# Unused identity products ahead of the compressed scores of prompt attention

## The chip, the cores and the metric

The kernel runs on one core of a Trainium2 chip. The metric is device time in microseconds of one launch. The kernel before took 3366.2 us (median of three runs, 3365.84 to 3368.9).

## The reference

One inference step of a two-layer decoder for a prompt of 1024 tokens and a sample group of 8 x 8 tokens that share weights. Layer 0 is an attention and convolution mixer, layer 1 a pooling mixer; each is followed by a SwiGLU feed-forward part. The change lies in the prompt's attention, which for 8 tiles of 128 queries and 2 key-value groups of 4 heads each computes three branches:

```
s_c = einsum('bqgrd,bngd->bqgrn', qi, kc) * scale      # 32 compressed keys
p_c = _masked_softmax(s_c, m_c, (-1,))
o_c = einsum('bqgrn,bngd->bqgrd', p_c, vc)
imp = sum(p_c over the 4 heads), summed over pairs      # importance of 64-key blocks
idx = top_k(imp + forced blocks, 8)                     # selected blocks
o_s = softmax attention over the selected blocks
o_w = softmax attention over the last 512 keys
return gt[..., 0:1] * o_c + gt[..., 1:2] * o_s + gt[..., 2:3] * o_w
```

## The kernel before, in words

All arithmetic is 32 bit. A large matrix product is made of three products of a high and a low part (`WH`, `WL`, `XH`, `XL`). Weights stream through a ring of three tiles, split into the two parts on POOL. The five engines run programs of their own, written out by hand, and meet at semaphores; each program is executed in the order in which it is written.

The prompt's attention runs from 538.7 us to about 1220 us. It goes through 16 head groups `m`, one for each pair of query tile `i = m // 2` and key-value group `g = m % 2`. Group `m` has one step for each block of 128 keys: up to 5 in the window branch and then `i + 1` in the selected branch, 132 steps in all. In a step, PE writes the scores of four heads to one PSUM bank with three or four products of 512 columns (`scores`, L820 to L825), ACT takes the exponential (L1134), and PE multiplies the result with the values (`values`, L836, eight records of 65 columns). PE issues the scores of step n + 1 ahead of the values of step n.

Between the scores of one step and the values of the one before stand the units (`unit`, L771). They prepare group `m + 1` while group `m` runs: the compressed scores (`cmp`, twelve products of 32 columns, L783 to L785), eight score rows whose maximum DVE takes (L805), the turned probabilities (`turn`, L788), the turned maxima and block choices (`rows`, L795), and for group `m` itself the compressed values (`cmpv`, L791). `out` (L799) turns a finished tile. Units alternate between two pairs of PSUM banks, and a unit waits until DVE or ACT has read the unit two places earlier (L778). For group 0 the units run ahead of the first step, after PE has waited for the end of the convolution's norm (`ln_ve`, L845). The list `between` (L370 on) spreads units evenly over the steps of a group: `cmpv` comes with the first step, and the next group's `cmp` with the same step or one of the next.

`IDR` is the 128 x 128 identity, kept for adding masks (L824). `QH` holds the high part of the queries, both groups in its 128 partitions, four heads by 1092 columns in its free dimension.

Of the kernel before, what the change touches and what calls it, by code (L numbers as in the profile page):

```python
# [35 lines left out]
HD, G, R = 64, 2, 4  # L36
# [18 lines left out]
TAKEN = -3.0e38  # L55
W_HIST = 512
MR = 18
PH = 15
PUP = PH + NP_TOK
PUS = PH + SS  # L60
PUW = PUP + SB * PUS
# [40 lines left out]
def build(nc, xT, wst, params, consts, att_c, smp_c, cosT, sinT, pe_t, cw_k, cw_v, hist_c, hist_p, invc,  # L102
# [4 lines left out]
    def place(name, shape, dt, at):  # L107
        return nc.alloc_sbuf_tensor_at(name, shape, dt, offset=at)

    def size(*dims):  # L110
        n = 4
        for d in dims:
            n *= d
        return -(-n // 32) * 32
# [67 lines left out]
    QH = place("QH", [P, R, TP], F32R, r_xh)  # L182
# [32 lines left out]
    def ffn_t(name, shape, dt=F32):  # L215
# [16 lines left out]
    SUM = place("SUM", [P, 2, PUW], F32, s_at)  # L232
    POUT = place("POUT", [P, KT, 9, PH], F32, s_at + size(2, PUW))
    INV = place("INV", [P, 4, 16], F32, s_at + size(2, PUW) + size(KT, 9, PH))
    assert s_at + size(2, PUW) + size(KT, 9, PH) + 256 <= end

    SQC = place("SQC", [P, CT, CH], F32, pb_at)
    MX = place("MX", [P, R, MR], F32, pb_at + size(CT, CH))
    CAUSR, FARR, IDR = [place(name, [P, P], F32R, pb_at + size(CT, CH) + size(R * MR) + n * size(P))
                        for n, name in enumerate(("CAUSR", "FARR", "IDR"))]  # L240
    PT = place("PT", [P, 4, R * P], F32, pb_at + size(2, 1056))
    assert size(CT, CH) + size(R * MR) + 3 * size(P) <= size(2, 1056) and size(1024) <= size(CT, CH)
    RSC = place("RSC", [P, NCH, CH], F32, r_t + 3 * size(TP))
# [3 lines left out]
    with ctx:  # L247
        PS = ctx.enter_context(nc.psum_tensor("PS", [P, 8, 512], F32))
# [83 lines left out]
        def key_blocks(i, kind):  # L332
            return range(max(0, i - 4), i + 1) if kind == WINDOW else range(i + 1)
# [27 lines left out]
        def taken(item):  # L361

            u = unit_of[item]
            return sum(a == by_act[u] for a in by_act[:u + 1])

        def unit_banks(item):
            return 2 * (unit_of[item] % 2)

        HALF = [slice(0, HD), slice(HD, P)]
        AT_ROWS = [HD, 0]  # L370
        STACK = [slice(0, HD + MR), slice(0, P)]

# [156 lines left out]
        def _(pe):  # L529
# [162 lines left out]
            for gi in range(4):  # L692
# [12 lines left out]
                for bb, g, rows, feat, q, at in pairs():  # L705
                    mm = pe.matmul(PS[rows, 5, 0:NB], q, KCT[feat, NB * (1 + 2 * gi + bb):NB * (2 + 2 * gi + bb)],
                                   start=True, stop=True)
# [6 lines left out]
                for bb, g, rows, feat, q, at in pairs():  # L714
                    for h in range(2):
                        pe.matmul(PS[rows, 2 + h, :], q, KVP[b2][feat, 8 * bb + 4 * h:8 * bb + 4 * h + 4, 0, :],
                                  start=True, stop=True)
# [53 lines left out]
            def unit(item):  # L771

                kind, m = item[0], item[1]
                i, g = (m // G, m % G) if kind != "out" else (m, 0)
                u, b = unit_of[item], unit_banks(item)
                tile_q = slice(i * P, (i + 1) * P)
                if u >= 2:
                    pe.wait_ge(a_act if by_act[u - 2] else a_dve, taken(flow[u - 2]))  # L778
                if kind == "cmp":
                    for r in range(R):  # L780
                        qh, ql = QH[HALF[g], r, tile_q], QLM[g][HALF[g], r, tile_q]
                        out = PS[:, b, r * NB:(r + 1) * NB]
                        pe.matmul(out, qh, KCH[HALF[g], :], start=True, stop=False)  # L783
                        pe.matmul(out, ql, KCH[HALF[g], :], start=False, stop=False)
                        mm = pe.matmul(out, qh, KCL[HALF[g], :], start=False, stop=True)  # L785
                elif kind == "turn":
                    pe.wait_ge(p_cpc, m + 1)
                    mm = pe.transpose(PS[:, b, 0:P], ST[:, 0:P], ident)  # L788
                elif kind == "cmpv":
                    pe.wait_ge(a_act, taken(("turn", m)))  # L790
                    mm = pe.matmul(PS[:, b, 0:R * HD], PTC[:, :], VBD[:, g, :], start=True, stop=True)  # L791
                elif kind == "rows":
                    pe.wait_ge(a_dve, taken((SELECTED, m, R - 1)))
                    for r in range(R):
                        mm = pe.transpose(PS[0:MR, b, r * P:(r + 1) * P], MX[:, r, :], ident)  # L795
                elif kind == "out":
                    pe.wait_ge(p_mixed, G * i + G)
                    for r in range(R):
                        mm = pe.transpose(PS[:, b, r * P:(r + 1) * P], OC[:, r, :, :].rearrange("p g d -> p (g d)"), ident)  # L799
                else:  # L800
                    keys = key_blocks(i, kind)
                    for h in range(-(-len(keys) // 4)):
                        w = min(4, len(keys) - 4 * h) * P
                        at = (keys[0] + 4 * h) * P
                        mm = pe.matmul(PS[:, b + h, 0:w], QH[HALF[g], item[2], tile_q], KE[kind][g][HALF[g], at:at + w],  # L805
                                       start=True, stop=True)
                mm.then_inc(a_full, 1)
# [38 lines left out]
            for item in maxima(0):  # L846
                unit(item)
            scores(0)
            for n in range(N_STEPS):
                if n + 1 < N_STEPS:  # L850
                    scores(n + 1)
                for item in between[n]:
                    if item != ("out", QT_N - 1):
                        unit(item)
                values(n)
            unit(("out", QT_N - 1))


# [70 lines left out]
        def _(act):  # L929
# [206 lines left out]
            def empty(item):  # L1136
# [9 lines left out]
                elif kind == "rows":  # L1146
                    i, g = m // G, m % G
                    act.wait_ge(a_full, unit_of[item] + 1)
                    act.activation(QLM[g][AT_ROWS[g]:AT_ROWS[g] + MR, :, i * P:(i + 1) * P],
                                   PS[0:MR, b, :].rearrange("p (r q) -> p r q", r=R), ACT.Copy).then_inc(a_act, 1)  # L1150
# [51 lines left out]
            for m in range(KT):  # L1202
                act.dma_start(UP[:, m, PUP:].rearrange("p (b u) -> p b u", b=SB)[:, :, 0:PH],
                              hist_p[:, m]).then_inc(hp_loaded, 16)
# [692 lines left out]
```

## Time and profile before

| | us |
|---|---|
| median of the runs | 3366.2 |
| the profiled execution, its own time | 3376.0 |
| its span | 3374.2 |
| PE busy in the span | 3157.1 (94%) |
| DVE busy | 1226.1 (36%) |
| ACT busy | 472.2 (14%) |
| mean granted TensorE clock | 0.858 of full speed |

The page cuts the span into 40 slices of 84 us; the row PEclk gives the TensorE clock granted in each in tenths of full speed (5 is 1.2 GHz, 9 or more close to 2.4 GHz all through). A granted clock of 0.76 in a short stretch means that the clock stood at half speed for part of it and at full speed for the rest. PE's time for one matmul includes its latency and so overlaps the next one's; the distance between two starts is the price of one in a row of them. The execution on which the profile was taken is 9.8 us longer than the median.

### The profile page before, as it was taken

To read this page: it belongs to the slowest core of one execution; us is meant where nothing else is said; L and a number is where in the kernel's file an instruction comes from. 1 tells how busy PE (TensorE), PEld (TensorE's weight loads), DVE (VectorE), ACT (ScalarE), POOL (GpSimd) and SP (SyncE) were. 2 spreads that over 40 slices of the span, in tenths; PEclk is the share of its full clock that TensorE was granted. 3 is DMA by queue.
4 is the path that set the end of the run, shared out by engine and by line. 5 is a ranking of instruction groups with operands and counts; after the bars stand their busy time and mean duration, and the time that the engine had idled before them with its cause. 6 is when DMAs were issued, how large, how long until landed. Compare 5 with 4: busy or idle time off the path is not lost.

```text
span 3374.2 us, 40264 instructions
## 1 busy us (share of the span) xinstructions
PE 3157.1 (94%) x16373; PEld 2839.4 (84%) x16373; DVE 1226.1 (36%) x2069; ACT 472.2 (14%) x692; POOL 666.9 (20%) x359
## 2 busy tenths in 40 slices
PE   8988786999999989999999999997989999999996
PEld 8987554667766678899999999887979999999994
DVE  4995125333323211523322222385152222332224
ACT  3020112111111110400000000142040000000002
POOL 3430000000000012222232222132203222223220
PEclk9987766555555569999999999998999999999998
DMA  4105530000000021011111111011101111111101
GB/s 151 51 19 154 134 112 0 0 1 1 0 0 1 0 91 38 26 44 44 37 50 44 44 44 44 25 44 38 38 19 48 46 44 44 44 37 47 46 19 53
DMA packets 82859, 145.11 MB, mean 43 GB/s; under 512 B 26382, under 2 KB 54286, under 8 KB 82446
## 3 DMA queue, kind: packets, MB, share of 16 engines
q1 hardware_dynamic: 60126, 129.68, 12.2%
q10 hardware_dynamic: 22640, 14.16, 1.5%
q8 instruction: 61, 1.00, 0.1%
q14 instruction: 32, 0.26, 0.0%
HBM read 134.88 MB, written 13.07 MB: 44 GB/s over the span
## 4 chain that ended last, share of the span: by engine, by line
PE 85%; DVE 10%; ACT 2%; issue 2%; DMA 1%; SPq 1%; DVEq 0%; ACTq 0%
PE PS L556 43%; PE PS L836 7%; PE PS L537 5%; PE PS L542 5%; PE PS L541 5%; PE PS L820 3%; PE PS L825 2%; PE PS L805 2%; DVE CA L1300 2%; PE PS L647 2%; PE PS L821 2%; PE PS L607 1%; DVE Y L1470 1%; PE PS L758 1%; PE PS L824 1%
## 5 line engine op out<-in xcount | busy, mean ns | idle before, releaser
L556 PE MATMUL PS<-XH,WH 128*128 128x364 f32 x3048 | 681.9, 332 | 59.6 <-ACTq L988 16.3
L516 POOL CAST WH<-RAW 128x1024 fp32r<-128x1024 f32 x177 | 200.0, 1130 | 2582.7 <-PE PS L556 1362.0
L556 PE MATMUL PS<-XH,WL 128*128 128x364 f32 x3048 | 677.8, 331 | 0.0
L556 PE MATMUL PS<-XL,WH 128*128 128x364 f32 x3048 | 677.8, 331 | 0.0
L556 PEld LDWEIGHTS PS<-XH,WH 128*128 128x128 f32 x3048 | 535.7, 190 | 63.0 <-issue 39.9
L556 PEld LDWEIGHTS PS<-XL,WH 128*128 128x128 f32 x3048 | 534.9, 190 | 0.0
L556 PEld LDWEIGHTS PS<-XH,WL 128*128 128x128 f32 x3048 | 534.8, 190 | 0.0
L518 POOL TENSOR_TENSOR WL<-RAW,WH 128x1024 fp32r<-128x1024 f32 x177 | 464.5, 2624 | 14.2
L1648 DVE TENSOR_TENSOR HT<-SL,PS 128x1092 f32<-128x1092 f32 x44 | 56.9, 1292 | 867.9 <-PE PS L556 851.2
L537 PE MATMUL PS<-HH,WH 128*128 128x364 f32 x1056 | 351.4, 333 | 15.5 <-DVE HL L1654 8.1
L542 PE MATMUL PS<-HL,WH 128*128 128x364 f32 x1056 | 348.3, 330 | 0.0
L541 PE MATMUL PS<-HH,WL 128*128 128x364 f32 x1056 | 348.1, 330 | 0.0
L1670 DVE TENSOR_TENSOR Y<-Y,PS 128x364 f32<-128x364 f32 x480 | 254.2, 533 | 225.7 <-PE PS L542 223.0
L836 PEld LDWEIGHTS PS<-VNAT,PT 128*128 128x128 f32 x1056 | 240.1, 328 | 35.4 <-ACT PT L1134 21.8
L836 PE MATMUL PS<-VNAT,PT 128*128 128x65 f32 x1056 | 248.9, 414 | 0.0
L537 PEld LDWEIGHTS PS<-HH,WH 128*128 128x128 f32 x1056 | 199.8, 189 | 23.0 <-DVE Y L1670 12.7
L541 PEld LDWEIGHTS PS<-HH,WL 128*128 128x128 f32 x1056 | 200.4, 190 | 0.5
L1300 DVE SCALAR_TENSOR_TENSOR CA<-UE,PR,CA 128x1024 f32<-128x1024 f32 x240 | 199.8, 908 | 0.4
L542 PEld LDWEIGHTS PS<-HL,WH 128*128 128x128 f32 x1056 | 199.8, 189 | 0.0
L1188 ACT ACTIVATE HH<-HT 128x1092 fp32r<-128x1092 f32 x44 | 49.2, 1117 | 981.7 <-PE PS L542 703.8
L1134 ACT ACTIVATE PT<-PS 128x512 f32<-128x512 f32 x132 | 78.8, 597 | 481.6 <-PE PS L825 481.6
L1182 ACT ACTIVATE SL<-PS 128x1092 f32<-128x1092 f32 x44 | 47.7, 1084 | 434.1 <-PE PS L556 429.3
(243 smaller groups left out, 2657.5 us busy)
## 6 DMA issues: line engine op xcount, KB each, us to landing
RAW<-wst SPq DMA_DIRECT2D x174, 512.0 KB, 3.4
KVP<-cache SPq DMA_DIRECT2D x64, 128.0 KB, 2.2
XRAW<-xT SPq DMA_DIRECT2D x8, 546.0 KB, 10.7
Y<-xT SPq DMA_DIRECT2D x8, 546.0 KB, 7.7
yT<-Y ACTq DMA_DIRECT2D x3, 1456.0 KB, 9.7
PG<-cache SPq DMA_DIRECT2D x64, 64.0 KB, 2.3
PG<-cache ACTq DMA_DIRECT2D x64, 64.0 KB, 2.3
win_old<-win_past SPq DMA_DIRECT2D x1, 4032.0 KB, 17.4
```

Source lines behind the costliest of these rows:

```text
L516: pool.tensor_copy(WH[:, s, :], RAW[:, s, :]).then_inc(hi_done, 1)
L518: pool.tensor_tensor(WL[:, s, :], RAW[:, s, :], WH[:, s, :].bitcast(F32), ALU.subtract).then_inc(w_split, 1)
L537: mm = pe.matmul(out, w[0], x[0], start=start, stop=False)
L541: pe.matmul(out, w[1], x[0], start=False, stop=False)
L542: return pe.matmul(out, w[0], x[1], start=False, stop=stop)
L556: mm = pe.matmul(PS[:, 3 * bank_set + c, 0:CH], w, x[:, k, c * CH:(c + 1) * CH], start=(q == 0 and w is hi and x is XH), stop=(q == len(ks ...
L647: mm = pe.matmul(out, w[:, p, :], src(p), start=(p == 0), stop=(p == NB - 1))
L820: pe.matmul(out, KL[kind][HALF[g], keys], qh, start=True, stop=False)
L836: mm = pe.matmul(PS[:, 6 if kind == WINDOW else 7, r * (HD + 1):(r + 1) * (HD + 1)], PT[:, n % 4, r * P:(r + 1) * P], VNAT[:, kind, kb, g, :],
L1134: act.activation(PT[:, n % 4, :], PS[:, 4 + n % 2, :], ACT.Exp, scale=SCALE).then_inc(p_exp, 1)
L1300: dve.scalar_tensor_tensor(out=dst, in0=src, scalar=w, in1=dst, op0=ALU.mult, op1=ALU.add).then_inc(conv_step, 1)
L1670: ins = dve.tensor_tensor(y, y, acc, ALU.add)
```

## The change

Ahead of the twelve products of every `cmp` unit, PE executes products of the identity with 4 x 128 columns of `QH` (512 columns, all 128 partitions), into the bank that the unit writes next: 32 of them for group 0 and 6 for each of the other 15 groups, 122 in all. Each starts a new accumulation, and so does the first real product, so nothing reads what they leave. No wait and no other instruction is added.

```diff
+WARM_START, WARM_GROUP = 32, 6
@@ unit(item)
                 if u >= 2:
                     pe.wait_ge(a_act if by_act[u - 2] else a_dve, taken(flow[u - 2]))
                 if kind == "cmp":
+                    for _ in range(WARM_GROUP if m else WARM_START):
+                        pe.matmul(PS[:, b, :].rearrange("p (r q) -> p r q", r=R), IDR[:, :], QH[:, :, tile_q], start=True, stop=True)
                     for r in range(R):
                         qh, ql = QH[HALF[g], r, tile_q], QLM[g][HALF[g], r, tile_q]
                         out = PS[:, b, r * NB:(r + 1) * NB]
```

Line numbers of the changed kernel are higher by one up to the new products and by three behind them. On PE, at the start of the attention, the kernel before has the variance of the convolution's norm (L616) and then the compressed scores of group 0:

```order
L607 MATMUL PS<-CA,CST 128x364 x12
L616 MATMUL PS<-SQC,CST 128x364 x12
L783 MATMUL PS<-KCH,QH 128x32
L784 MATMUL PS<-KCH,QLM_86 128x32
L785 MATMUL PS<-KCL,QH 128x32
```

The changed kernel has at the same place:

```order
L608 MATMUL PS<-CA,CST 128x364 x12
L617 MATMUL PS<-SQC,CST 128x364 x12
L782 MATMUL PS<-QH,IDR 128x512 x32
L786 MATMUL PS<-KCH,QH 128x32
L787 MATMUL PS<-KCH,QLM_86 128x32
L788 MATMUL PS<-KCL,QH 128x32
```

The 32 products stand between the norm's last product and group 0's first, behind PE's wait for `ln_ve`.

Inside group 12, where the compressed scores of group 13 are prepared, PE executes in the kernel before (L820 to L825 are a step's scores, L791 the compressed values, L836 a step's values):

```order
L791 MATMUL PS<-VBD,PTC 128x256
L836 MATMUL PS<-VNAT,PT 128x65 x4
L820 MATMUL PS<-QH,KL_93 128x512
L821 MATMUL PS<-QH,KE_90 128x512
L825 MATMUL PS<-QLM_86,KE_90 128x512
L783 MATMUL PS<-KCH,QH 128x32
L784 MATMUL PS<-KCH,QLM_87 128x32
L785 MATMUL PS<-KCL,QH 128x32
```

and in the changed kernel:

```order
L794 MATMUL PS<-VBD,PTC 128x256
L839 MATMUL PS<-VNAT,PT 128x65 x4
L823 MATMUL PS<-QH,KL_93 128x512
L824 MATMUL PS<-QH,KE_90 128x512
L828 MATMUL PS<-QLM_86,KE_90 128x512
L782 MATMUL PS<-QH,IDR 128x512 x6
L786 MATMUL PS<-KCH,QH 128x32
L787 MATMUL PS<-KCH,QLM_87 128x32
L788 MATMUL PS<-KCL,QH 128x32
```

The six products stand between a step's scores and the twelve small products; everything behind them on PE, the values of the step before first, comes later by what they take.

## Rows read from the trace of the kernel before

**Rows 1.** The page: TensorE clock by slice, and the chain that ended last.

```profile
PEclk9987766555555569999999999998999999999998
...
PE 85%; DVE 10%; ACT 2%; issue 2%; DMA 1%; SPq 1%; DVEq 0%; ACTq 0%
```

**Rows 2.** Stretches of attention: length, busy time by engine, granted clock, DMA share, GB/s.

```profile
core 0: us, PE busy (x) PEld busy (x) DVE busy (x) ACT busy (x) POOL busy (x), PEclk, DMA share, GB/s
538.70:555.50 16.80, 12.59 (x35) 7.93 (x35) 6.33 (x36) 4.38 (x8) 0.00 (x0) 0.50 0.00 1
...
1060.60:1122.20 61.60, 61.60 (x186) 42.70 (x185) 17.92 (x45) 8.82 (x16) 0.00 (x0) 0.51 0.00 0
...
sum 681.30, PE 662.70 PEld 462.01 DVE 217.28 ACT 104.80 POOL 0.00; mean PE 41.42 PEld 28.88 DVE 13.58 ACT 6.55 POOL 0.00
```

**Rows 3.** Line L783: what PE waited for ahead of it (us, times).

```profile
  DVE RSC L1432: 12.0, 1
```

**Rows 4.** PE's timeline at half clock: start, duration, instruction.

```profile
1055.73 0.63 PE L825 MATMUL PS<-QLM,KE 128*128 128x512 f32 x1
1056.16 1.80 PE L836 MATMUL PS<-VNAT,PT 128*128 128x65 f32 x8
1057.89 0.79 PE L820 MATMUL PS<-QH,KL 64*128 64x512 f32 x1
...
1059.04 0.79 PE L825 MATMUL PS<-QLM,KE 128*128 128x512 f32 x1
...
1060.61 0.39 PE L783 MATMUL PS<-KCH,QH 64*128 64x32 f32 x1
...
1063.28 1.97 PE L836 MATMUL PS<-VNAT,PT 128*128 128x65 f32 x8
```

**Rows 5.** PE's timeline in one stretch of attention at full clock.

```profile
800.38 0.50 PE L820 MATMUL PS<-QH,KL 64*128 64x512 f32 x1
...
801.04 0.50 PE L825 MATMUL PS<-QLM,KE 82*128 82x512 f32 x1
...
801.47 0.28 PE L783 MATMUL PS<-KCH,QH 64*128 64x32 f32 x1
...
802.91 1.42 PE L836 MATMUL PS<-VNAT,PT 128*128 128x65 f32 x8
```

**Rows 6.** Two-microsecond stretches around the attention's two rises of the clock.

```profile
800.00:802.00 2.00, 2.00 (x11) 1.33 (x11) 0.00 (x0) 0.42 (x1) 0.00 (x0) 0.97 0.03 8
802.00:804.00 2.00, 2.00 (x17) 1.97 (x16) 0.85 (x3) 0.17 (x1) 0.00 (x0) 0.89 0.00 0
804.00:806.00 2.00, 2.00 (x5) 0.93 (x4) 0.02 (x1) 0.31 (x1) 0.00 (x0) 0.50 0.00 0
...
1120.00:1122.00 2.00, 2.00 (x9) 1.54 (x9) 0.58 (x2) 0.00 (x0) 0.00 (x0) 0.76 0.00 0
1122.00:1124.00 2.00, 2.00 (x16) 1.75 (x16) 0.17 (x1) 0.60 (x1) 0.00 (x0) 1.00 0.00 0
1124.00:1126.00 2.00, 2.00 (x9) 1.29 (x8) 0.70 (x3) 0.31 (x1) 0.00 (x0) 0.60 0.00 0
```

**Rows 7.** PE's timeline in a projection at full clock.

```profile
1290.03 0.67 PE L556 MATMUL PS<-XH,WL 128*128 128x364 f32 x3
1290.54 0.67 PE L556 MATMUL PS<-XH,WH 128*128 128x364 f32 x3
```

**Rows 8.** PE alone, start of the projection after the attention: length, busy, granted clock.

```profile
1232.00:1234.00 2.00, 2.00 (x9) 0.60 1.02 416
1234.00:1236.00 2.00, 2.00 (x14) 1.00 1.03 423
```

**Rows 9.** The compression stage (L647, weight loads as long as products), columns as in rows 2.

```profile
310.00:320.00 10.00, 10.00 (x47) 9.37 (x46) 0.00 (x0) 0.00 (x0) 0.00 (x0) 1.00 0.07 19
...
332.00:336.00 4.00, 2.56 (x12) 2.47 (x13) 0.00 (x0) 0.00 (x0) 0.00 (x0) 0.99 0.14 40
336.00:340.00 4.00, 4.00 (x20) 3.97 (x19) 0.00 (x0) 0.00 (x0) 0.00 (x0) 0.58 0.65 178
```

## The prediction

> **What bounds the kernel now.** I read the page's clock row first. TensorE is granted nearly full speed in most slices and 5 or 6 tenths in slices 7 to 14, and the chain that ended last is PE's for 85% [rows 1]. Then I cut the low part, the prompt's attention, at the first compressed score of each head group. It lasts 681.3 us, with PE busy for 662.7 and idle for 18.6; DVE works 217.3 us and ACT 104.8 us of it [rows 2]. The first group still waits for DVE (12.6 of 16.8 us busy), a late one not at all (61.6 of 61.6), at 0.50 and 0.51 of the clock. So attention is bound by PE, and by a PE at 1.2 GHz although it never rests. Whoever raises the clock there shortens it; whoever adds a product there pays for it in full, since no engine hides PE's time.
>
> What the full clock is worth stands in the trace, because the clock rises twice during attention by itself. The time from a step's first score product to its third is 1.15 us at half clock (1057.89 to 1059.04) [rows 4] and 0.66 us at full clock (800.38 to 801.04) [rows 5]. The twelve small products of `cmp` take 2.67 us (1060.61 to 1063.28) against 1.44 us (801.47 to 802.91) [rows 4, 5]. The ratios are 0.57 and 0.54; I take 0.56. One microsecond at full clock then does what takes 1.79 us at half clock and gives back 0.79 us.
>
> How long a rise lasts is the question. The one at 800 us has mean clocks of 0.97 and 0.89 in two stretches of 2 us and then 0.50: (0.47 + 0.39) / 0.5 x 2 = 3.4 us. The one near 1121 us gives (0.26 + 0.50 + 0.10) / 0.5 x 2 = 3.4 us as well [rows 6]. PE was busy all through both, and both held a `cmp` unit, products of 32 columns with 64 rows. The clock fell right after it.
>
> **The cost of the products.** Each is 512 columns with 128 partitions at both ends, and each uses the same kind of operands as the one before. A 512-column product over 128 partitions is followed by the next instruction after 0.43 us at half clock (1055.73 to 1056.16) [rows 4]; with a change of partitions in between a score product takes 0.58 us (half of 1.15). I take 0.43 and keep 0.58 for the range. At full clock three products of 364 columns take 0.51 us (1290.03 to 1290.54) [rows 7], which is 0.24 us for 512 columns.
>
> - Heads of groups 1 to 15, if the clock is low when they come: 15 x 6 x 0.43 = 38.7 us.
> - Head of group 0: 32 products. They stand behind PE's wait for the convolution's norm, for which it waits 12.0 us [rows 3], so that idle time does not hide them. A dense projection that begins at half clock is at 0.60 on average over 1232 to 1234 us and at 1.00 afterwards [rows 8]. The rise thus comes some 3 us after the start at about 1230.5; as it need not come at once, I estimate 4.5 us. That makes 10 products at 0.43 and 22 at 0.24, together 9.6 us. Behind them follows group 0, where PE has the most idle time; I give it one rise as short as those of the trace, 3.4 x 0.79 = 2.7 us.
> - What is behind them on PE is late by as much: the values of the step before, so DVE's mixing, and the next scores, so ACT's exponentials. Both engines have slack (a third and a sixth of the stage busy), and nothing else is moved: no DMA, no queue of SP or POOL. Weights of the next projection are already in the ring, so a later end of attention shifts the rest as it is. The products also read SBUF and write an empty bank; I price that at nothing, and if the bank write stalled something it would be the `cmp` unit itself, which the range's upper end covers.
>
> **What the rises give back.** Six wide products after a step's three or four score products make 3.5 to 4.5 us of nearly unbroken wide streaming, which is denser than anything the attention has now, and of the kind on which the projection rose. I expect a rise at 14 of the 15 heads. It comes during the products or just behind them, so the `cmp` unit, after which both existing rises ended, falls into the time right after it. I take half of the rises at the trace's short 3.4 us and half at twice that, 5.1 us on average: 14 x 5.1 x 0.79 = 56.4 us. The two rises that exist already are probably replaced: 2 x 3.4 x 0.79 = 5.4 us lost.
>
> Sum: 38.7 + 9.6 - 2.7 - 56.4 + 5.4 = -5.4 us. The profiled execution, 3376.0 us (a span of 3374.2 and 1.8 around it), would come to 3370.6. It was 9.8 us longer than the median, so the same difference gives 3366.2 - 5.4 = 3360.8, rounded to 3361 us. With all rises short (14 x 2.7 = 37.6) the sum is +13.4, 3380 us; with all of them long (75.2) it is -24.2, 3342 us. These are this case's own bounds.
>
> **The rivals.**
>
> *The clock stays up for much of each group.* In the compression stage TensorE held 1.00 while half of its time went to weight loads (47 products of 128 columns in 10 us), and it fell only after a stretch with a hole, 2.56 of 4 us busy, down to a mean of 0.58 [rows 9]. A step of attention is not obviously lighter than that, and the six products may carry the clock over the `cmp` unit. If 12 heads had 14 us each at full clock, that is 168 us x 0.79 = 132.7 back. The 90 products would cost nearer 0.33 each, 30 us. Sum: 30 + 9.6 + 5.4 - 132.7 = -88 us, 3278 us; half as much time at full clock gives some -25 us and meets the first case. Against it speak the two rises of the trace, which ended after 3.4 us with PE busy [rows 6].
>
> *The full clock all through.* 662.7 us of PE work x 0.44 = 291.6 back, less 122 x 0.24 = 29.3 for the products and 5.4 for the rises that are counted twice: -257 us, 3109 us, and more like 3130 since DVE's 217 us would stand in 425. For this PE must be kept in the high state by being busy. That is also what the Trainium skill says ("TensorE: Matmul & The Clock Gate", section "Why this matters for your kernels"): keep TensorE busy continuously, let no idle gap of some microseconds come between bursts, and the clock stays up. By that rule attention, busy from end to end, would have run at full clock long ago, and the measurement differs: 61.6 of 61.6 us busy at 0.51 [rows 2]. So the measurement decides.
>
> *Slower: products paid at half clock, rises too few or too short.* The place is the `cmp` unit behind the six products. If the clock rises at only half of the heads, and falls after 3.4 us because twelve products of 32 columns follow, the give-back is 7 x 2.7 = 18.9 us. With no rise for group 0, whose units wait for DVE, 38.7 + 9.6 + 5.4 - 18.9 = +34.8, 3401 us; at 0.58 us a product 48 to 50. It decides as soon as full clock in attention sums to less than (38.7 + 9.6 + 5.4) / 0.79 = 68 us, some 4.5 us for each of the 15 heads. It is the exact reverse of the first case, which has 75 us. That the products do not lift the clock at all is its far end: +54 us and more.
>
> **How the numbers follow.** What a measurement can tell from no change here is about 0.2%, 6.7 us. The first case (rises of 3.4 to 6.8 us at most heads) has a chance of 0.52: 0.20 for faster by more than that, 0.18 within, 0.14 slower, since its -24 to +13 lies around zero. Long spells have 0.24, the full clock all through 0.06, both faster. Too few rises have 0.18, slower. Together: faster 0.50, same 0.18, slower 0.32. The likeliest case's own range is 3342 to 3380. The range for 8 in 10 reaches down to 3272, which leaves out the full clock and the best of the long spells, and up to 3395, which leaves out the worst of the last rival.
>
> **What would show each step.** The granted clock in 2 us stretches around each head: rises at nearly all of them (first case) or at few (last rival), and their length, 3.4 to 6.8 us or 14. The distance between starts in a row of six products: 0.43 us low, 0.24 us high. The mean granted clock over attention, 0.50 now: about 0.55 in the first case, 0.65 with long spells, near 1 for the third. The time from the first product of group 0 to the first compressed score: 9.6 us. The rest of the kernel should be as before, to a few microseconds. I am wrong in mechanism if attention gets shorter with the clock unchanged, and wrong in size if a rise outlasts the steps behind the `cmp` unit, which the trace of before never shows.

## The result, and the profile after

The changed kernel takes 3400.3 us (median of three runs, 3391.8 to 3407.2) against 3366.2 before. It is slower by 34 us, the time of the rival "products paid at half clock, rises too few or too short" (3401). The ratio is 1.0097, 95% interval 1.0073 to 1.0122. Ratios are taken over the runs, so they can differ a little from the quotient of the two medians. A second measurement, with six runs of it and 23 of the kernel before, gave 3395.4 against 3366.9, ratio 1.0078 (1.0057 to 1.0099). All ratios leave out runs more than 1.5% above a kernel's fastest, which matters only for "behind the unit" below (five of its twelve) and for the last experiment (three of its six).

The page of the changed kernel shows the same picture of the clock as [rows 1]:

```profile
span 3390.0 us, 40508 instructions
PEclk9987786555555569999999999998999999999998
```

Attention in stretches, as in [rows 2], from the first new product at 523.6 us to the last value product at 1236.2 us:

```profile
core 0: us, PE busy (x) PEld busy (x) DVE busy (x) ACT busy (x) POOL busy (x), PEclk, DMA share, GB/s
523.60:548.80 25.20, 20.71 (x67) 14.39 (x68) 6.33 (x36) 3.99 (x8) 0.00 (x0) 0.64 0.00 1
...
721.90:760.00 38.10, 38.10 (x114) 26.00 (x112) 14.02 (x42) 5.62 (x11) 0.00 (x0) 0.50 0.00 0
...
912.30:961.00 48.70, 48.70 (x155) 33.82 (x154) 15.18 (x42) 7.27 (x14) 0.00 (x0) 0.54 0.00 0
...
sum 712.40, PE 692.77 PEld 483.32 DVE 217.27 ACT 105.17 POOL 0.00; mean PE 43.30 PEld 30.21 DVE 13.58 ACT 6.57 POOL 0.00
```

Attention is 712.4 us instead of 681.3, 31 us longer, with PE still the engine that sets it (692.8 busy). DVE does the same work (217.3 us). The span grew by only 15.8 us, because the stages ahead ended 15 us earlier in this execution (523.6 against 538.7); what stands behind attention took 2153 us in both. Starts between 523.6 and 541.1 us occur in the profiles of all kernels below, and the kernel before itself spreads from 3361 to 3384 us over its runs on the chips of the experiments. So attention is what I compare between profiles, and medians between times.

PE's timeline of the changed kernel shows the price of the products at the start and at a head that lifts the clock (start, duration, instruction; the distance to the next start is the price):

```profile
523.64 10.18 PE L782 MATMUL PS<-QH,IDR 128*128 128x512 f32 x32 [10.25 <-DVE RSC L1435]
533.75 0.28 PE L786 MATMUL PS<-KCH,QH 64*128 64x32 f32 x1
...
570.85 2.96 PE L782 MATMUL PS<-QH,IDR 128*128 128x512 f32 x6
573.74 0.28 PE L786 MATMUL PS<-KCH,QH 64*128 64x32 f32 x1
```

The block of 32 takes 10.1 us (predicted 9.6), and it stands behind a wait of 10.25 us for the norm as it did before [rows 3]. Six products at the second head take 2.9 us. Two-microsecond stretches around three heads show what happens to the clock (PE busy, PEld, DVE, ACT, POOL, then the granted clock):

```profile
722.00:724.00 2.00, 2.00 (x7) 1.51 (x5) 0.00 (x0) 0.60 (x1) 0.00 (x0) 0.50 0.00 0
724.00:726.00 2.00, 2.00 (x9) 1.45 (x8) 0.00 (x0) 0.00 (x0) 0.00 (x0) 0.50 0.00 0
...
912.00:914.00 2.00, 2.00 (x5) 1.55 (x6) 0.00 (x0) 0.60 (x1) 0.00 (x0) 0.50 0.00 0
914.00:916.00 2.00, 2.00 (x13) 1.38 (x11) 0.00 (x0) 0.00 (x0) 0.00 (x0) 0.80 0.00 0
916.00:918.00 2.00, 2.00 (x15) 1.62 (x14) 0.87 (x3) 0.31 (x1) 0.00 (x0) 1.00 0.00 0
918.00:920.00 2.00, 2.00 (x6) 1.16 (x6) 0.37 (x1) 0.60 (x1) 0.00 (x0) 0.56 0.00 0
...
1078.00:1080.00 2.00, 2.00 (x13) 1.43 (x12) 0.00 (x0) 0.00 (x0) 0.00 (x0) 0.84 0.00 0
1080.00:1082.00 2.00, 2.00 (x14) 1.58 (x13) 0.87 (x3) 0.31 (x1) 0.00 (x0) 1.00 0.00 0
1082.00:1084.00 2.00, 2.00 (x6) 1.19 (x6) 0.29 (x1) 0.60 (x1) 0.00 (x0) 0.52 0.01 4
```

At the head of group 7 (721.9 us) the six products run and the clock stays at 0.50. At the heads of groups 11 and 14 it rises at their end and is back at half speed 3.4 us later ((0.30 + 0.50 + 0.06) / 0.5 x 2), of which the `cmp` unit takes 1.4 us, about as in [rows 6]. Over all of attention the trace has a rise at 8 of the 15 heads (groups 2, 3, 4, 6, 11, 12, 14, 15), seven of 3.4 us and one of 6.8 us, and 6.8 us at the start: 37.5 us at full clock against 6.8 us before. The profile of the second measurement has the same eight. One of them is not the work of the products. At the head of group 15 the step's scores already run at full pitch (the next starts 0.34 us later), 1 us before the first product:

```profile
1136.84 0.50 PE L823 MATMUL PS<-QH,KL 64*128 64x512 f32 x1
1137.18 0.39 PE L824 MATMUL PS<-QH,KE 64*128 64x512 f32 x1
...
1137.83 1.55 PE L782 MATMUL PS<-QH,IDR 128*128 128x512 f32 x6
```

Both rises of the kernel before begin in the same way, with the scores ahead of a head [rows 5, 6]. So the products lifted the clock at seven heads.

### The profile page after: what moved, and what is told of

The parts are those of the page before. It is cut to its first block, busy times and chain, and to the rows that moved or that the text cites. A ratio compares the mean times of both kernels' runs of the same rounds, so it can differ in the third digit from the quotient of the medians.

```text
span 3390.0 us, 40508 instructions
## 1 busy us (share of the span) xinstructions
PE 3172.2 (94%) x16495; PEld 2850.7 (84%) x16495; DVE 1226.6 (36%) x2069; ACT 472.2 (14%) x692; POOL 667.4 (20%) x359
## 4 chain that ended last, share of the span: by engine, by line
PE 85%; DVE 9%; ACT 2%; issue 2%; DMA 1%; SPq 1%; DVEq 0%; ACTq 0%
PE PS L557 43%; PE PS L839 7%; PE PS L538 5%; PE PS L543 5%; PE PS L542 5%; PE PS L823 3%; PE PS L828 2%; PE PS L808 2%; DVE CA L1303 2%; PE PS L648 2%; PE PS L824 2%; PE PS L782 1%; PE PS L608 1%; DVE Y L1473 1%; PE PS L827 1%
## 6 DMA issues: line engine op xcount, KB each, us to landing
XRAW<-xT SPq DMA_DIRECT2D x8, 546.0 KB, 10.2
```

## The experiments

All were timed beside the kernel before. "Full clock" is the time at full speed from the start of the first product or compressed score to the start of the last value product in the profiled execution, and "attention" is that stretch. The account is the prediction's own: 681.8 us before, plus 5.4 for its two rises, plus the products at half-clock price, less 0.79 us per us of full clock. The profiled executions of "behind the unit" and of the three kernels below it in the table were 13 to 19 us faster than their medians, so their attention is a little short of what the medians would show.

| kernel | products | full clock, us | attention by the account | attention measured | median, us | before, us | ratio (95%) |
|---|---|---|---|---|---|---|---|
| the change | 122 | 37.5 | 687.2 + 52.5 - 29.6 = 710.1 | 712.5 | 3400.3 | 3366.2 | 1.0097 (1.0073 to 1.0122) |
| start only | 32 | 6.8 | 687.2 + 13.8 - 5.4 = 695.6 | 696.2 | 3375.9 | 3370.0 | 1.0019 (1.0003 to 1.0036) |
| heads only | 90 | 51.2 | 687.2 + 38.7 - 40.4 = 685.5 | 688.2 | 3382.3 | 3370.0 | 1.0021 (1.0005 to 1.0037) |
| heads, half array | 90 | 3.4 | 687.2 + 38.7 - 2.7 = 723.2 | 722.9 | 3404.2 | 3370.0 | 1.0103 (1.0081 to 1.0124) |
| behind the unit | 90 | 95.6 | 687.2 + 38.7 - 75.5 = 650.4 | 657.2 | 3366.1 | 3370.0 | 0.9927 (0.9892 to 0.9962) |
| twelve per head | 180 | 150.2 | 687.2 + 77.4 - 118.7 = 645.9 | 654.4 | 3355.6 | 3366.9 | 0.9955 (0.9933 to 0.9977) |
| twelve late, ahead | 120 | 95.6 | 687.2 + 51.6 - 75.5 = 663.3 | 664.5 | 3365.2 | 3375.2 | 0.9957 (0.9929 to 0.9986) |
| twelve late, behind | 120 | 194.6 | 687.2 + 51.6 - 153.7 = 585.1 | 593.1 | 3290.1 | 3375.2 | 0.9759 (0.9730 to 0.9788) |

The account meets all eight within 8.5 us, over a spread of 130 us, so price and give-back were right. It is a little low where most time is at full clock. For "behind the unit" the median of all twelve runs says more than the ratio.

**The change again.** No edit.

> The changed kernel once more, unaltered, on the chip of its parts, with more runs than the three it has. Theory A: price 38.7 us at the heads and about 10 us at the start; by the parts measured alone (+6 for the start, +12 for the heads by medians) +18 to +30 us against before. Rival E (the first three runs were typical): +34 us, and then the start's and the heads' parts are worth more together than alone.

Measured +28.5 us by medians, inside Theory A's range and short of Rival E's +34. But the parts alone (+5.9 and +12.3) do not add up to it, as Rival E had it; it ran on chip 10 and the parts on chip 6, and the medians by themselves could hardly tell the difference. The traces tell it: heads alone had 51.2 us at full clock, the change 37.5 us of which 4.6 lie inside its own block at the start (529.1 to 533.7). The same six products at the same head lift the clock in one kernel and not in the other. At the head of group 10 the first row is from the heads alone (products from 851.7 us), the second from the change (from 855.8 us):

```profile
854.00:856.00 2.00, 2.00 (x17) 1.78 (x16) 0.19 (x1) 0.00 (x0) 0.00 (x0) 1.00 0.00 0
858.00:860.00 2.00, 2.00 (x9) 1.35 (x7) 0.00 (x0) 0.00 (x0) 0.00 (x0) 0.50 0.00 0
```

**The start alone.**

```diff
-WARM_START, WARM_GROUP = 32, 6
+WARM_START, WARM_GROUP = 32, 0
```

> Only the 32 products ahead of group 0 are kept, none at the other 15 heads. Theory A (each product costs its pitch, 0.43 us at half clock and 0.22 to 0.24 at full; what comes back is the time at full clock): first product to first compressed score about 10 us, one rise during it that ends in group 0, attention otherwise with the one or two rises that come by themselves; +7 to +10 us against before. Rival B (the loss of the change is the block at the start): +25 to +35 us, nearly all of the change's +34.

Measured +5.9 us, a little under Theory A's +7 to +10: the block costs a little, and rival B falls. Attention has the rise in the block and none of its own. From the first product to the first compressed score it is 10.2 us.

**The heads alone.**

```diff
-WARM_START, WARM_GROUP = 32, 6
+WARM_START, WARM_GROUP = 0, 6
```

> Only the six products at each of the 15 heads, none at the start. Theory A: rises at about half of the heads, 3.4 us each, 38.7 us of products less 2.7 us per rise: +15 to +28 us. Rival B: +0 to +8 us. In the first case of the prediction (rises at 14 heads, 5.1 us) it would be -15.

+12.3 us by medians, and 13 rises in the profile, eleven of them 3.4 us long. Two (groups 7 and 15) begin about 1 us ahead of their products, so the products lifted the clock at eleven heads. More rises than Theory A said, a time just under its range (+15 to +28), and still no gain: 13 short rises give back what 90 products cost, and no more. This is near the case that I forecast as the likeliest in number of rises, and it is slower, not faster, because the rises are short.

**Half of the array.**

```diff
-IDR[:, :], QH[:, :, tile_q], start=True, stop=True
+IDR[HALF[g], :], QH[HALF[g], :, tile_q], start=True, stop=True
```

> As the heads alone, but each product uses 64 of the 128 partitions (the group's half of the identity and of the queries): the same 512 columns, the same time, half of the array. Theory A in its form 'what lifts the clock is work of the whole array': no rise at the heads, products at 0.43 to 0.59 us each, +38 to +50 us against before, that is the price with nothing given back. Rival C (a rise at a head is brought about by any unbroken row of products, however many partitions): as many rises as with full products and the same time as with the heads alone, within 5 us.

+34.1 us by medians and +41.1 us of attention: 90 products at 0.43 us plus one rise fewer is 41.4. The one rise left, at 807.6 us, begins with the scores ahead of group 9's head, 1.1 us before the first product, so the products can't have caused it; the kernel before has a rise of its own at that head (800 us, [rows 6]). No other head has one. The timelines at the heads of group 9 and of group 14, and the clock at the latter:

```profile
807.67 0.50 PE L823 MATMUL PS<-QH,KL 64*128 64x512 f32 x1
...
808.75 1.66 PE L782 MATMUL PS<-QH,IDR 64*128 64x512 f32 x6
...
1079.53 1.05 PE L794 MATMUL PS<-VBD,PTC 128*128 128x256 f32 x2
1080.51 2.93 PE L782 MATMUL PS<-QH,IDR 64*128 64x512 f32 x6
1083.24 0.23 PE L786 MATMUL PS<-KCH,QH 64*128 64x32 f32 x1
```

```profile
1080.00:1082.00 2.00, 2.00 (x6) 1.19 (x5) 0.42 (x1) 0.36 (x1) 0.00 (x0) 0.50 0.00 0
1082.00:1084.00 2.00, 2.00 (x9) 1.70 (x7) 0.00 (x0) 0.00 (x0) 0.00 (x0) 0.50 0.00 0
1084.00:1086.00 2.00, 2.00 (x10) 1.96 (x10) 0.08 (x1) 0.00 (x0) 0.00 (x0) 0.50 0.03 8
```

Rows of six that take 2.73 us (1080.51 to 1083.24), as at full width, leave the clock where it is. Rival C falls: the same busy time on half of the array lifts the clock at no head, on the whole array at eleven. This is also the price of the products by itself.

**Behind the unit.** The six products follow the twelve small ones and write the unit's second bank, which `cmp` does not use.

```diff
+WARM_BEHIND = 6
                 mm.then_inc(a_full, 1)
+                if kind == "cmp":
+                    for _ in range(WARM_BEHIND if m else 0):
+                        pe.matmul(PS[:, b + 1, :].rearrange("p (r q) -> p r q", r=R), IDR[:, :], QH[:, :, tile_q], start=True, stop=True)
```

> Six full products per head again, but behind the twelve small compressed score products, in the unit's second bank, instead of ahead of them; none at the start. Theory A in its form 'the small products right behind the six end the rise': the rises are fewer or as many (about 7 of 15), but a rise now meets steps of wide products and lasts 6.8 us or more in many cases: 15 to 40 us faster than with the products ahead, so between -25 and +5 us against before. Rival D (a rise lasts 3.4 us whatever comes behind it): the same time as with the products ahead, +15 to +28 us.

The twelve runs form two groups: six at 3335 to 3348 us and six at 3385 to 3396. The profile is of the first. From head to head in it:

```profile
766.00:795.90 29.90, 29.33 (x148) 21.76 (x147) 15.78 (x45) 6.44 (x12) 0.00 (x0) 0.91 0.00 1
795.90:833.50 37.60, 37.60 (x145) 26.30 (x144) 14.43 (x45) 7.15 (x13) 0.00 (x0) 0.67 0.00 0
833.50:868.50 35.00, 34.42 (x171) 25.04 (x170) 17.30 (x45) 7.64 (x14) 0.00 (x0) 0.91 0.00 1
868.50:916.00 47.50, 47.50 (x156) 33.22 (x155) 15.18 (x42) 7.64 (x14) 0.00 (x0) 0.56 0.00 1
```

One rise lasted 37.5 us, another 30.7 us; a group that takes 44.4 us before (757.1 to 801.5) took 29.9 us. So attention's own steps hold the full clock once they have it. Rival D falls: a rise need not end after 3.4 us. But only 8 rises came (one of them, at 969.5 us, ahead of its head), and by the median of all runs the kernel is 4 us faster than before, which is nothing that can be told. The slower six, at a median of 3388.8, would be explained by some 32 us at full clock instead of 95.6: (3370.0 + 38.7 + 5.4 - 3388.8) / 0.79, an estimate. The mean granted clocks on record agree, 0.862 to 0.865 for these six and 0.876 to 0.880 for the others. Which rises they lacked, no profile shows.

**Twelve per head.** `WARM_GROUP = 12`, no block at the start.

> Twelve full products at each of the 15 heads instead of six, none at the start. Theory A (a row of six, 2.6 us at half clock, is too short to lift the clock wherever it falls; a row twice as long always does, and its second half and what follows run at full clock): rises at all 15 heads, at least 3.4 us each and often 6.8 us. Price 90 x 0.43 + 90 x 0.22 = 58 us, back 15 x 5.1 x 0.79 = 60 us or more, where the second row of products takes part of that itself: -20 to +10 us against before. Rival F (rises come by chance at half of the heads, whatever is done there): 77 us of products less 20 us, +50 to +60 us.

-11.3 us by medians, with twice the products. The clock is up at or right behind each of the 15 heads (13 rises, two of them carried over the next head). The two longest are 37.5 and 44.4 us. Rival F falls.

**Twelve, only at groups 6 to 15, ahead of the unit.** `range(12 if m >= 6 else 0)`.

> Twelve products ahead of the cmp unit as before, but only at the ten heads of groups 6 to 15. Against the same twelve at all 15 heads this takes away 60 products at heads 1 to 5, where the rises gave 3.4 to 10 us each. Theory A: these five heads cost 5 x (8 x 0.43 + 4 x 0.22) = 22 us and give back some 20 us, so the time changes by less than 8 us; against before -5 to -25 us. Compared with the row behind the unit it tells what the place alone is worth: Theory A 30 to 50 us, Rival H nothing.

-10.0 us, the same as with all 15 heads within what can be told, as expected. Nine rises, five of them under 7 us.

**Twelve, only at groups 6 to 15, behind the unit.** The edit of "behind the unit" with 12 products where `m >= 6`.

> Twelve full products behind the cmp unit instead of ahead of it, and only at the ten heads of groups 6 to 15, whose groups are long and where PE doesn't wait. Theory A (a long enough row always lifts the clock, and behind the unit the rise meets steps instead of the small products): a rise at nearly each of the ten heads, lasting to the next cmp unit in some of them, 140 to 180 us at full clock; price 10 x (8 x 0.43 + 4 x 0.22) = 43 us, back 160 x 0.79 = 126 us less what the products themselves take of it, some 15 us: -45 to -75 us against before. Rival H (what was gained behind the unit in half of the runs was luck of the start): no better than with twelve products ahead of it, -10 to -20 us, and again two groups of times.

3290.1 us (3273.8 to 3309.7) against 3375.2: -85 us, faster than all others and than I expected, with no gap in its times like that of "behind the unit". The profile, from the head of group 8 to that of 11, then from that of 14 to the end:

```profile
739.40:770.90 31.50, 30.93 (x154) 23.04 (x153) 15.78 (x45) 6.44 (x12) 0.00 (x0) 0.91 0.00 1
770.90:809.60 38.70, 38.64 (x151) 27.23 (x150) 14.52 (x45) 7.15 (x13) 0.00 (x0) 0.70 0.00 0
809.60:846.50 36.90, 36.32 (x177) 26.44 (x176) 17.31 (x45) 7.63 (x14) 0.00 (x0) 0.90 0.00 1
...
981.10:1022.60 41.50, 40.93 (x199) 29.03 (x198) 17.92 (x45) 8.83 (x16) 0.00 (x0) 0.92 0.00 1
1022.60:1117.60 95.00, 95.00 (x321) 68.69 (x321) 18.04 (x50) 17.59 (x29) 0.00 (x0) 0.57 0.00 0
```

The last group but one, 61.6 us before [rows 2], takes 41.5 us. The timeline behind its unit:

```profile
983.74 4.85 PE L811 MATMUL PS<-QH,IDR 128*128 128x512 f32 x12
988.43 1.00 PE L840 MATMUL PS<-VNAT,PT 128*128 128x65 f32 x8
989.36 0.50 PE L824 MATMUL PS<-QH,KL 64*128 64x512 f32 x1
```

The twelve products take 4.7 us, and what follows is the values of a step (0.93 us instead of 1.7 to 1.9) and scores at full pitch: the rise meets steps, not small products. The place alone is worth 75 us between this kernel and the last one. Rival H falls. The two also differ in the bank that the products write; that this plays no part was not tested, but full clock explains the difference: 99 us more of it make 78 us, against 71 us in attention.

**One product ahead of every step's scores, none at the heads.**

```diff
                 qh = QH[HALF[g], :, tile_q]
+                for _ in range(WARM_STEP):
+                    pe.matmul(out, IDR[:, :], QH[:, :, tile_q], start=True, stop=True)
```

> One full product ahead of the scores of each of the 132 steps and none at the heads. Theory A: without a row of products nothing lifts the clock except by chance, one to three rises; each single product costs 0.43 us and the change of partitions to the next, 0.6 to 0.7 us: 132 x 0.43 to 132 x 0.70 = +57 to +92 us. Rival I (the steps need only a little more work to lift and hold the clock): faster than before.

+65.6 us (3440.8 against 3375.2, ratio 1.0194, 1.0168 to 1.0219), two rises, attention 753.2 us: 132 products at a net (753.2 + 5.4 - 687.2) / 132 = 0.54 us. In its timeline a product holds PE for 0.71 us before the scores:

```profile
903.27 0.77 PE L824 MATMUL PS<-QH,IDR 128*128 128x512 f32 x1
903.98 0.79 PE L825 MATMUL PS<-QH,KL 64*128 64x512 f32 x1
904.57 0.62 PE L826 MATMUL PS<-QH,KE 64*128 64x512 f32 x1
```

Rival I falls: without a long row the steps don't lift the clock, except for the two short rises of 3.4 us.

**Twelve per head and one per step.**

> Twelve products at each of the 15 heads and one more ahead of the scores of each of the 132 steps, in the bank that the scores write next. Theory A (what the steps lack to hold the full clock is work of the whole array; the trace behind the cmp unit held it for 30 to 37 us at a time where it was met at the right place): full clock for 250 to 330 us of the attention, which ends after 570 to 620 us: -60 to -110 us. Rival G (the full clock can't be held by steps with so many weight loads): 222 products at 0.43 us less some 15 short rises, +40 to +60 us.

-11.9 us (3355.0 against 3366.9, ratio 0.9962, 0.9941 to 0.9982). It misses Theory A's size by 50 us. Full clock rose to 218.5 us, with spells of 75.1, 41.0 and 37.5 us, so rival G is wrong that steps can't hold it. But the spells come late (from 733 us on), and 312 products eat what they give (attention by the account 687.2 + 77.4 + 71.3 - 172.6 = 663.3 us, measured 671.1). The clock held longer with one more product per step, and it was not worth its price.

**Ten per head, one between the four heads' compressed scores, one per step.** The middle ones write the unit's second bank.

> Ten products at each of the 15 heads, one between each of the four heads' compressed scores (in the unit's second bank), and one ahead of the scores of each step. Theory A in its form 'the cmp unit is where a held clock falls': the clock rises at a head and is carried over the next cmp units, full clock for 330 to 400 us, attention of 510 to 560 us: -110 to -170 us. If the cmp unit is not the weak place, no better than with twelve products and one per step. Rival G: +45 us or more.

+101 us by the median of all six runs (3468.0 against 3366.9; 3419 to 3497), +72 us by that of the three in the ratio (3439.2; ratio 1.0212, 1.0153 to 1.0272). Theory A failed here by 180 us or more. Full clock was 160.4 us, not 330 or more. All 13 rises end 3 to 6 us after a head's first small product, though wide products now stand between the small ones:

```profile
856.69 0.28 PE L788 MATMUL PS<-KCH,QH 64*128 64x32 f32 x1
...
857.13 0.50 PE L787 MATMUL PS<-QH,IDR 128*128 128x512 f32 x1
857.55 0.28 PE L788 MATMUL PS<-KCH,QH 64*128 64x32 f32 x1
...
859.71 1.87 PE L843 MATMUL PS<-VNAT,PT 128*128 128x65 f32 x8
861.34 0.77 PE L826 MATMUL PS<-QH,IDR 128*128 128x512 f32 x1
```

A middle product costs 0.42 us even at full clock (857.13 to 857.55), where the next in a row starts after 0.23, and the step behind the unit is at half clock again. All 45 middle products ran at full clock. The account counts at half-clock price, 0.42 / 0.56 = 0.75 us each. With that, 0.43 for the ten and 0.54 for the step's it gives 687.2 + 64.5 + 71.3 + 33.8 - 126.7 = 730.1 us of attention against 742.7 measured; 13 us stay open. Single products strewn among others are dear and don't carry the clock over the unit. Why ten per head ahead of it did worse than twelve was not separated.

## Why the prediction was wrong

- *What bounds attention*: right. PE sets it in every kernel, and DVE's 217 us never became the bound, even at 593 us of attention.
- *The price*: right. 0.43 us at half clock (the half-array kernel pays 90 x 0.43), 10.1 us for the block instead of 9.6, because the clock rose 5.5 us after its start and not 4.5. Nothing hid them.
- *What a microsecond at full clock gives back*: right, 0.79, by the table.
- *"I expect a rise at 14 of the 15 heads"*: this step failed. The change has 8, of which the products caused 7. The reason that I gave, six products and the step's scores make 3.5 to 4.5 us of unbroken wide streaming, counted score products with 64 partitions (two of a step's three or four) as if they were full ones; the half-array kernel shows that a row of such products does not lift the clock. What is left is mainly six full products, 2.6 us, and they lift it at 7 heads (the change) or at 11 (heads alone). Within 1 us of the end of a row of twelve the clock was up, at every one of the 50 heads that had one, in four kernels.
- *"half of the rises at twice that, 5.1 us on average"*: failed too. Seven of the eight were 3.4 us. The `cmp` unit stood right behind each, which I had seen in the trace and then averaged away; moved behind it, the same products gave one rise of 37.5 us and one of 30.7 among eight. With 8 rises of 3.8 us on average, 24.3 us come back, not 56.4, and the sum is 38.7 + 9.6 - 2.7 - 24.3 + 5.4 = +26.7 us, against 31 us in attention and 28.5 to 34 by medians. The weakest term besides is the 2.7 us given to group 0: its rise lay mostly within the block, and 2.2 us of it behind, 1.7 us back.
- *The rivals*: the slower one had mechanism and place right, and its chance of 0.18 was too low. That its 3401 meets the median to 1 us is in part luck: it counted 24 us at full clock and no rise for group 0, and the trace has 37.5 us, 6.8 of them there; the second measurement came to +28.5. Long spells do exist, but for another placement than the change's. The Trainium skill's rule that a TensorE kept busy stays at full clock ("TensorE: Matmul & The Clock Gate", section "Why this matters for your kernels") does not hold in the changed kernel either: from 912.3 us on it was busy for 48.7 of 48.7 us at a mean of 0.54.
- The break-even of 68 us at full clock fits: the change had 37.5 and lost. With fewer products it lies lower, at 56 us for the heads alone, which had 51.2 and lost; twelve products behind the unit had 194.6 and won.
- One reading was loose. For the compression stage I wrote that half of TensorE's time went to weight loads; the row has them busy for 9.37 of 10 us [rows 9]. The sums do not use it.
- Still open: what decides whether six products lift the clock at a given head, and why the change had fewer rises than its heads alone (its eight are all among their 13). That the times of the kernel with six behind the unit fall in two groups shows that the instructions alone do not decide it.

## What to carry to other kernels

Before filler work is added to lift TensorE's clock, count its price at half clock and ask what runs right behind it, because that work receives the gain or ends the rise. Make one row of full-array products long enough to lift the clock every time (twelve here, where six were not), and put it behind the thin work and ahead of the dense, only where the dense part is long. A filler that lifts the clock only sometimes costs about what it gives.

## What the runs showed of the hardware

- Rows of six products over 64 of 128 partitions keep PE equally busy and do not lift the clock (at none of 15 heads), where those over 128 partitions do at 7 and at 11 heads.
- Once raised, the clock is held by steps that did not raise it: spells of 30 to 48 us without a product in the steps, in work that ran at 0.51 for 61.6 us before [rows 2]. Eleven of the thirteen spells above 30 us, in six kernels, ended within 6 us of the first of a head's twelve products of 64 partitions and 32 columns. It is no fixed end: the other two outlasted a head by some 13 us, and one of the eleven, of 75.1 us, had passed over a head before.
- A 512-column product over 128 partitions costs 0.43 us in a row at half clock, but singly, ahead of products with 64 partitions, the next starts after 0.71 us (a net 0.54 us for each). Between small ones at full clock it costs 0.42 us instead of 0.23.
